# The second FFN's weight blocks cast from f32 in token tiles 0 and 1, and their bf16 copies stored in tile 1

## The chip, the cores and the metric

The kernel runs on the 8 cores of one Trainium2 chip. The metric is the device time of the slowest core in microseconds (us). All 8 cores run the same program on different tokens: each core has 2048 tokens of one sequence and the 128 before them (the halo, called H or -1 in the code). There is no exchange between cores; every core reads all weights from HBM by itself.

## The reference

One layer of a decoder, in f32, on x of 2 x 8192 tokens and 1024 channels:

```python
x = x + 0.5 * swiglu(rmsnorm(x, ffn1_norm[l]), ffn1_w_gate[l], ffn1_w_up[l], ffn1_w_down[l])
h = rmsnorm(x, mix_norm[l])
proj = h @ w_in[l]
glu_a, glu_b, q, k, v, g_conv, g_attn = jnp.split(proj, bounds, axis=-1)
conv_out = conformer_conv_branch(glu_a, glu_b, conv_dw_w[l], conv_dw_b[l],
...
attn_out = sliding_window_gqa_sinks(q, k, v, attn_sinks[l]) @ attn_w_o[l]
...
x = x + merged @ w_out[l]
x = x + 0.5 * swiglu(rmsnorm(x, ffn2_norm[l]), ffn2_w_gate[l], ffn2_w_up[l], ffn2_w_down[l])
```

`swiglu(x, wg, wu, wd)` is `(silu(x @ wg) * (x @ wu)) @ wd` with a hidden width of 2816. The conv branch is a gate, a causal depthwise convolution of width 31, a layer norm, a swish and a projection. The attention is grouped (16 query heads, 4 key heads) over a window of 128. The change touches only how the weights of the last line reach the core, not what is computed.

## The kernel before, in words

**Tiles and steps.** A core's 2048 tokens are cut into four tiles of 512 (t = 0 to 3), and the halo goes with tile 0. The work of a tile is a row of steps, each named by a tuple: `("gu", f, t, b)` is hidden chunk b (0 to 21) of FFN f's gate and up products (16 matmuls), `("dn", f, t, dc)` is output chunk dc (0 to 7) of its down product (22 matmuls); f is 0 for the first FFN and 1 for the second. The mixer's steps are `kv`, `q`, `glu`, `uin` and `conv` (the depthwise convolution on TensorE; `uin` loads its shifted input RR back from HBM, where `glu` put it through `ush`), `at` (the attention of one unit, 16 a tile, run as a pipeline over steps k: scores at k, softmax on the other engines, transposes three steps on, the product with V four steps on), `lns`, `lnb`, `lna` (the layer norm), `gin`, `gout` and `wo`.

**Order.** `schedule()` (before L180) merges two streams, the mixer of all tiles and the FFNs in the order `FFNS`, by a table of costs. So the second FFN's tile t runs woven into the mixer's tile t + 1: `gu(1, 0, ..)` and `dn(1, 0, ..)` stand among the mixer's steps of tile 1, `gu(1, 1, ..)` and `dn(1, 1, ..)` among those of tile 2. In this text the stretch from `gu(1, 0, 0)` to the first step of the first FFN's tile 2 is called stage 1, and that from `gu(1, 1, 0)` to the first step of the first FFN's tile 3 stage 2. The two hold nearly the same steps, one tile apart.

**Weights.** Weights are used in blocks: a block `("A", n)` is 128 x 2048 elements (512 KB in bf16), `("D", n)` 128 x 1408 (352 KB), `("W", n)` the convolution's. The second FFN has 22 A blocks (A 56 to A 77) and 16 D blocks (D 16 to D 31), 38 in all. SBUF holds 8 slots of them (`ws`, NW = 8). A tile needs every block once, so all of them pass through the slots once a tile. In tile 0 a block comes from the f32 weights (`wall`, `wd`, `w2`) with a DMA of POOL that casts; once it is used for the first time, SP stores the bf16 slot to a scratch tensor in HBM (`wac`, `wdc`). In tiles 1 to 3 SP loads that copy, by a plain bf16 DMA. `Plan` (L288) gives each block its slot and lists, by step, which blocks are fetched (`fetch`) and which are stored (`keep`):

```python
            self.fetch.setdefault(0 if m is None else min(last[m] + (1 if self.blocks[m][0] else 2), first[n]), []).append(n)
            if t == 0:
                self.keep.setdefault(first[n], []).append(n)
```

m is the block that held the slot before. The fetch stands one step behind m's last use, and two where m is a block of tile 0.

**Queues and waits.** Each engine walks the same row of steps and does its part of each; what it has to wait for holds up everything behind it in its own program. In `pool_program` and `sp_program` the fetches of a step stand ahead of the step's own work. A fetch goes through `slot_free` (L587): it waits for the last matmul that reads m, and, where m has been stored, for the store to land. In `sp_program` the stores of a step stand behind its work, and each waits for its block to land (`landed`, L571). POOL's own work in the at steps is a copy of the sinks into S, which the row maximum on DVE waits for, and Pr, the normalised probabilities, which TensorE's transposes wait for; in `dn` and `wo` it adds the squares for the next norm, in `q` and `kv` the rotary's halves, in `conv` the sums for the layer norm. SP has besides its fetches and stores the `ush` store, the RR loads (four a convolution chunk), the X loads and the stores of the output.

**Lines.** TensorE's FFN and projection matmuls are recorded at L617, the down product's at L650, the norm sums at L628 and L635, the convolution's at L688, the scores' at L705, the transposes' at L715, the products with V at L726, wo's at L749. POOL's fetches are L1065, S L1117, Pr L1123, the squares' sums L1076. SP's fetches are L1150, RR L1187, stores L1196, X loads L1161.

Of the kernel before, what the change touches and what calls it, by code (L numbers as in the profile page):

```python
# [180 lines left out]
    return out  # L181


def unit(w):

    return w // UNITS, w % UNITS // 4, w % 4 // 2, w % 2
# [100 lines left out]
class Plan:  # L287


    def __init__(self, steps):  # L290
        self.banks, self.tm, self.qb, self.ws = Ring(), Ring(), Ring(), Ring()
        at = {st: i for i, st in enumerate(steps)}
        self.blocks, self.block_of, self.last_group, self.fetch, self.keep = [], {}, [], {}, {}
        first, last = [], []
        for i, st in enumerate(steps):
            for name, choice, blocks, done in groups(st):
                self.banks.give(name, choice, i, at[done])
                if name[0] in ("k", "q"):
                    self.qb.give(name, range(3), i, at[done])
                t = max(st[2] if st[0] in ("gu", "dn") else st[1], 0)  # L300
                for b in blocks:
                    if (t, b) not in self.block_of:
                        self.block_of[t, b] = len(self.blocks)
                        self.blocks.append((t, b))
                        first.append(i), last.append(i), self.last_group.append(name)
                    n = self.block_of[t, b]
                    last[n], self.last_group[n] = i, name
            for name, done in temps(st):
                self.tm.give(name, range(NTM), i, at[done])
        for n, (t, b) in enumerate(self.blocks):  # L310
            self.ws.give(n, range(NW), first[n], last[n])
            m = self.ws.before[n]
            self.fetch.setdefault(0 if m is None else min(last[m] + (1 if self.blocks[m][0] else 2), first[n]), []).append(n)
            if t == 0:
                self.keep.setdefault(first[n], []).append(n)
        self.glus = {st[1:]: i for i, st in enumerate(s for s in steps if s[0] == "glu")}

# [38 lines left out]
def build_nc():  # L356
# [18 lines left out]
    plan = Plan(steps)  # L375

    with ExitStack() as es:
# [192 lines left out]

        def landed(n):  # L571

            y = (wl if plan.blocks[n][0] == 0 else wc)[plan.ws.slot[n]]
            return y, y.of(n)

        def source(key, copy):
# [477 lines left out]
        def pool_program(pool):  # L1054
            tt = pool.e.tensor_tensor
            for i, st in enumerate(steps):
                for n in plan.fetch.get(i, ()):
                    t, key = plan.blocks[n]
                    if t == 0:
                        slot_free(pool, n)  # L1060
                        if n == 2:
                            for c in range(8):
                                pool.wait_ge(xl[c], xl[c].of(0, c))
                        y = wl[plan.ws.slot[n]]
                        pool.e.dma_start(out=slot(n), in_=source(key, False)).then_inc(y.h, y.mark(n))  # L1065
# [72 lines left out]
        def sp_program(sp):  # L1138
            dma = sp.e.dma_start
            dma(out=misc[:], in_=misc_d).then_inc(k_misc.h, k_misc.mark(0))  # L1140
            for i, st in enumerate(steps):
                for n in plan.fetch.get(i, ()):
                    t, key = plan.blocks[n]
                    if t:
                        slot_free(sp, n)
                        m = plan.block_of[0, key]
                        y = wk[plan.ws.slot[m]]
                        sp.wait_ge(y, y.of(m))
                        y = wc[plan.ws.slot[n]]
                        dma(out=slot(n), in_=source(key, True)).then_inc(y.h, y.mark(n))  # L1150
                kind, t = st[0], st[-1]
                if kind == "xload":
                    if t == H:
                        dma(out=Xh, in_=xT_d[:, 0:HALO].rearrange("(c p) t -> p c t", p=128)).then_inc(xhl.h, xhl.mark(0))
                    else:
                        b0 = HALO + t * NT
                        for c in range(8):
                            if t or c % 2 == 0:
                                y = xl[8 * (t % 2) + c]
                                sp.wait_ge(ol[c], ol[c].of(t - 2, c))  # L1160
                                dma(out=X[t % 2][:, c, :], in_=xT_d[128 * c:128 * c + 128, b0:b0 + NT]).then_inc(y.h, y.mark(t, c))  # L1161
                elif kind == "pos":
                    if t == H:
                        dma(out=cos_h.bitcast(I32), in_=pos_d[:, 0:HALO]).then_inc(poshl.h, poshl.mark(0))
                    else:
                        sp.wait_ge(r2, r2.of("q", t - 1, 7))
                        dma(out=cos_t[:].bitcast(I32), in_=pos_d[:, HALO + t * NT:HALO + t * NT + NT]).then_inc(posl.h, posl.mark(t))
                elif kind == "glu":
                    t, cc = st[1:]
                    sp.wait_ge(uk, uk.of(t, cc))  # L1170
                    u, N = plan.glus[t, cc], width(t)
                    b0 = 0 if t == H else HALO + t * NT
                    dma(out=ush_d[cc][:, b0:b0 + N], in_=uT[:, u % 3, 0:N]).then_inc(ul[u % 3].h, ul[u % 3].mark(u))
                elif kind == "uin":
                    t, cc = st[1:]
                    y = rl[cc % NRR]
                    if t == 0:
                        u = plan.glus[H, cc]
                        sp.wait_ge(ul[u % 3], ul[u % 3].of(u))
                        sp.wait_ge(mm, mm.of("dn", 0, H, 7))  # L1180
                    u = plan.glus[t, cc]
                    sp.wait_ge(ul[u % 3], ul[u % 3].of(u))
                    last = [c for c in range(8) if c % NRR == cc % NRR][-1]
                    sp.wait_ge(mm, mm.of("cv", t, cc - NRR) if cc >= NRR else mm.of("cv", t - 1, last))
                    b0 = HALO + t * NT - 31
                    for k in range(4):
                        dma(out=RR[32 * k:32 * k + 32, cc % NRR, :, :],  # L1187
                            in_=ush_d[cc][:, b0 + k:b0 + k + RW].rearrange("(g c) t -> c g t", g=4)).then_inc(y.h, y.mark(t, cc, k))
                elif kind == "n4x":
                    for c in range(8):  # L1190
                        sp.wait_ge(outk, outk.of(t, c))
                        dma(out=outT_d[128 * c:128 * c + 128, t * NT:t * NT + NT], in_=X[t % 2][:, c, :]).then_inc(ol[c].h, ol[c].mark(t, c))
                for n in plan.keep.get(i, ()):
                    sp.wait_ge(*landed(n))
                    y = wk[plan.ws.slot[n]]
                    dma(out=source(plan.blocks[n][1], True), in_=slot(n)).then_inc(y.h, y.mark(n))  # L1196
# [138 lines left out]
```

## Time and profile before

| what | us |
|---|---|
| median of the 2 timed runs | 1784.79 |
| the two runs | 1777.22 and 1792.37 |
| the profiled execution, its own time | 1779.51 |
| its span, first to last instruction, slowest core (core 5) | 1778.5 |
| spans of the 8 cores | 1761.5 to 1778.5 |
| busy TensorE matmul, core 5 | 1644.8 |
| busy DVE, ACT, POOL | 842.4, 624.5, 517.4 |

The span is one execution on core 5; times inside it count from its first instruction. "PE" is TensorE's matmuls, "PEclk" the share of TensorE's full clock that was granted, "DMA share" the mean busy share of the core's 16 DMA engines, q0 the queue of the DMAs that POOL issues and q1 that of SP's.

### The profile page before, as it was taken

To read this page: it belongs to the slowest core of one execution; us is meant where nothing else is said; L and a number is where in the kernel's file an instruction comes from. 1 tells how busy PE (TensorE), PEld (TensorE's weight loads), DVE (VectorE), ACT (ScalarE), POOL (GpSimd) and SP (SyncE) were. 2 spreads that over 40 slices of the span, in tenths; PEclk is the share of its full clock that TensorE was granted. 3 is DMA by queue.
4 is the path that set the end of the run, shared out by engine and by line. 5 is a ranking of instruction groups with operands and counts; after the bars stand their busy time and mean duration, and the time that the engine had idled before them with its cause. 6 is when DMAs were issued, how large, how long until landed. Compare 5 with 4: busy or idle time off the path is not lost.

```text
span 1778.5 us, 28513 instructions; the slowest of 8 cores (1761.5 to 1778.5 us)
## 1 busy us (share of the span) xinstructions
PE 1644.8 (92%) x9316; PEld 755.2 (42%) x9316; DVE 842.4 (47%) x1337; ACT 624.5 (35%) x1278; POOL 517.4 (29%) x508
## 2 busy tenths in 40 slices
PE   4998897998877989999999999999999999899996
PEld 1654443444323434444444444444444444344443
DVE  2443543666124556733335466634345567613432
ACT  3212323555112246533212256543212256522211
POOL 1113131635231255622102235523002244513001
PEclk9999998999997999999999999999999999899998
DMA  9999979834996799995445485374445495344532
GB/s 190 211 239 207 231 174 197 230 129 99 221 223 171 200 227 221 215 261 209 153 123 189 132 213 146 122 263 151 144 131 182 133 226 124 128 135 151 169 126 96
DMA packets 118110, 315.32 MB, mean 177 GB/s; under 512 B 14544, under 2 KB 36304, under 8 KB 117968
## 3 DMA queue, kind: packets, MB, share of 16 engines
q1 hardware_dynamic: 100400, 257.68, 46.5%
q0 software_dynamic: 16848, 54.73, 20.0%
q8 instruction: 80, 1.31, 0.3%
q10 hardware_dynamic: 720, 1.09, 0.2%
q14 instruction: 62, 0.51, 0.1%
HBM read 300.80 MB, written 67.37 MB: 207 GB/s over the span
## 4 chain that ended last, share of the span: by engine, by line
PE 69%; DMA 17%; DVE 5%; issue 3%; ACT 3%; SPq 2%; POOL 2%; DVEq 0%; ACTq 0%; POOLq 0%
PE ps L617 47%; PE ps L650 14%; DMA wac<-ws 6%; DMA ws<-wall 3%; DMA wdc<-ws 3%; PE ps L749 2%; DMA ws<-wd 2%; PE ps L688 2%; DMA X<-xT 2%; PE ps L715 1%; DVE sm L1019 1%; DMA ush<-uT 1%; SPq L1187 1%; PE ps L726 1%; PE ps L705 1%
## 5 line engine op out<-in xcount | busy, mean ns | idle before, releaser
L617 PE MATMUL ps<-xnF,ws 128*128 128x512 bf16 x2816 | 640.2, 384 | 21.5 <-DVE xnF L931 8.6
L617 PEld LDWEIGHTS ps<-xnF,ws 128*128 128x128 bf16 x2816 | 273.0, 98 | 371.9 <-issue 64.7
L617 PE MATMUL ps<-xnM,ws 128*128 128x512 bf16 x1344 | 311.6, 384 | 12.0 <-DVE cvo L998 5.6
L650 PE MATMUL ps<-Hb,ws 128*128 128x512 bf16 x1408 | 311.2, 380 | 7.8 <-DMA ws<-wd 7.0
L942 DVE SCALAR_TENSOR_TENSOR tm<-tm,ps 128x512 f32<-128x512 f32 (+1 forms) x198 | 127.2, 643 | 270.8 <-ACT tm L803 268.6
L803 ACT ACTIVATE tm<-ps 128x512 f32<-128x512 f32 (+1 forms) x198 | 110.9, 560 | 361.1 <-PE ps L617 354.9
L650 PEld LDWEIGHTS ps<-Hb,ws 128*128 128x128 bf16 x1408 | 136.2, 98 | 174.7 <-issue 16.0
L617 PEld LDWEIGHTS ps<-xnM,ws 128*128 128x128 bf16 x1344 | 129.9, 99 | 176.0 <-issue 31.1
L1076 POOL TENSOR_TENSOR accF<-accF,tm 128x512 f32<-128x512 f32 x56 | 73.6, 1314 | 409.6 <-ACT tm L771 402.1
L1123 POOL TENSOR_TENSOR Pr<-S,sm 128x1024 bf16<-128x1024 f32 x64 | 123.0, 1922 | 142.0 <-DVE sm L1006 122.6
L945 DVE SCALAR_TENSOR_TENSOR Hb<-tm,ps 128x512 bf16<-128x512 f32 x176 | 121.1, 688 | 54.1 <-PE ps L617 48.8
L862 ACT ACTIVATE S<-S,sm 128x257 f32<-128x257 f32 x256 | 126.4, 498 | 3.9 <-DVE sm L1021 3.9
L771 ACT ACTIVATE tm<-X 128x512 f32<-128x512 f32 x84 | 52.5, 628 | 195.7 <-DVE X L950 162.4
L950 DVE SCALAR_TENSOR_TENSOR X<-ps,X 128x512 f32<-128x512 f32 x64 | 43.7, 688 | 161.4 <-PE ps L650 161.2
L1051 DVE SCALAR_TENSOR_TENSOR tm<-tm,ps 128x512 f32<-128x512 f32 x64 | 43.6, 687 | 148.4 <-PE ps L617 148.4
L1065 POOL DMA_DIRECT2D ws<-wall x78 | 43.0, 554 | 236.5 <-PE ps L617 128.7
L1019 DVE TENSOR_REDUCE sm<-S 128x4 f32<-128x1028 f32 x64 | 78.3, 1224 | 41.6 <-POOL S L1117 32.6
L891 ACT ACTIVATE tm<-ps,hcols_sb 128x512 f32<-128x512 f32 x64 | 43.4, 686 | 137.5 <-PE ps L617 137.4
L1135 POOL TENSOR_TENSOR cvo<-tm 128x512 bf16<-128x512 f32 x32 | 41.1, 1286 | 159.5 <-DVE tm L1051 159.5
L1015 DVE TENSOR_TENSOR S<-ps,masks_sb 128x512 f32<-128x512 f32 x128 | 80.7, 672 | 0.0
L688 PE MATMUL ps<-RR,ws 128*32 128x512 bf16 x1024 | 62.8, 388 | 8.4 <-DMA RR<-ush 8.4
L617 PE MATMUL ps<-cT,ws 128*128 128x512 bf16 x256 | 61.6, 384 | 7.5 <-DMA ws<-wall 7.5
(132 smaller groups left out, 1517.8 us busy)
## 6 DMA issues: line engine op xcount, KB each, us to landing
ws<-wac SPq DMA_DIRECT2D x246, 512.0 KB, 4.2
wac<-ws SPq DMA_DIRECT2D x82, 512.0 KB, 11.8
ws<-wall POOLq DMA_DIRECT2D x78, 512.0 KB, 14.4
ws<-wdc SPq DMA_DIRECT2D x96, 352.0 KB, 3.1
RR<-ush SPq DMA_DIRECT2D x128, 135.0 KB, 5.7
ws<-wd POOLq DMA_DIRECT2D x32, 352.0 KB, 12.4
wdc<-ws SPq DMA_DIRECT2D x32, 352.0 KB, 9.0
outT<-X SPq DMA_DIRECT2D x32, 256.0 KB, 4.8
```

Of the source, the lines that this page charges most:

```text
L617: m = mul(p[:, 0:N], lhsT=w[:, c, sub * 128:sub * 128 + 128], rhs=rhs[:, c, 0:N], start=c == 0, stop=c == 7)
L650: m = mul(p[:, 0:N], lhsT=w[:, j, :], rhs=h[:, fc, 0:N], start=fc == 0, stop=fc == NFC - 1)
L688: m = mul(p[32 * g:32 * g + 32, :], lhsT=w[:, cc % 2, g, 32 * j:32 * j + 32], rhs=RR[:, cc % NRR, g, 4 * j:4 * j + NT], start=j == 0, stop ...
L771: f_(out=out[:, 0:N], in_=src, func=AF.Square).then_inc(sq.h, sq.mark(*name))
L803: f_(out=out[:, 0:N], in_=bank("g", f, t, b)[:, 0:N], func=AF.Tanh, scale=0.5).then_inc(th.h, th.mark(f, t, b))
L862: f_(out=S[:, u % 3, h, 0:257], in_=S[:, u % 3, h, 0:257], func=AF.Exp, scale=0.125, bias=sm[:, u % 4, 1, h:h + 1], accum_out=sm[:, u % 4, ...
L942: stt(out=y[:, 0:N], in0=y[:, 0:N], scalar=1.0, in1=bank("g", f, t, b)[:, 0:N], op0=ALU.add, op1=ALU.mult).then_inc(gs.h, gs.mark(f, t, b))
L945: stt(out=h_of(t)[:, b, 0:N], in0=y[:, 0:N], scalar=0.5, in1=bank("u", f, t, b)[:, 0:N], op0=ALU.mult, op1=ALU.mult).then_inc(hk.h, hk.mar ...
L1015: tt(out=S[:, w % 3, 2 * e:2 * e + 2, 0:256], in0=bank("sc", w, e)[:, :].rearrange("p (h k) -> p h k", h=2), in1=masks[:, var:var + 1, :]. ...
L1019: dve.e.tensor_reduce(out=sm[:, w % 4, 0, :], in_=S[:, w % 3, :, 0:257], axis=AX.X, op=ALU.max).then_inc(mx.h, mx.mark(w))
L1076: tt(out=a[:, 0:N], in0=a[:, 0:N], in1=tile("sq", *st)[:, 0:N], op=ALU.add).then_inc(ak.h, ak.mark(*st))
L1123: tt(out=Pr[:, u % 2, :, :], in0=S[:, u % 3, :, 0:256], in1=sm[:, u % 4, 3, :].rearrange("p (h k) -> p h k", k=1).to_broadcast([128, 4, 256]),
```

## The change

A function `kept_at(key)` names the tile whose blocks are stored: 1 for the second FFN's (A 56 and up, D 16 and up), 0 for all others. Four places ask it. `Plan` lists the store at that tile. `pool_program` fetches every block up to and including that tile from the f32 weights, with a cast; `sp_program` fetches only those behind it, and waits for the store of that tile's block. `landed` takes the semaphore of the engine that fetched.

```diff
+def kept_at(key):
+
+    return 1 if key[0] == "A" and key[1] >= 56 or key[0] == "D" and key[1] >= 16 else 0
...
-            if t == 0:
+            if t == kept_at(b):
                 self.keep.setdefault(first[n], []).append(n)
...
-            y = (wl if plan.blocks[n][0] == 0 else wc)[plan.ws.slot[n]]
+            t, key = plan.blocks[n]
+            y = (wl if t <= kept_at(key) else wc)[plan.ws.slot[n]]
...
-                    if t == 0:
+                    if t <= kept_at(key):
                         slot_free(pool, n)
...
-                    if t:
+                    if t > kept_at(key):
                         slot_free(sp, n)
-                        m = plan.block_of[0, key]
+                        m = plan.block_of[kept_at(key), key]
```

So 38 casting loads are added on POOL's queue in tile 1, in place of 38 bf16 loads on SP's, and 38 stores move from tile 0 to tile 1. Tiles 2 and 3 are as before. The steps, the slots and the step at which each block is fetched stay the same. Lines of the changed kernel are 6 higher in these programs (L1071 for L1065, L1156 for L1150, L1202 for L1196, L1193 for L1187).

**SP in stage 1**, from the last `ush` of the mixer's tile 1 on. Here `wac<-ws` and `wdc<-ws` are stores, `ws<-wac` fetches, `RR<-ush` the convolution's input. Before:

```order
L1173 DMA ush<-uT 128x512
L1187 DMA RR<-ush 32x4x540 x4
L1196 DMA wac<-ws 128x2048
L1187 DMA RR<-ush 32x4x540 x4
L1196 DMA wac<-ws 128x2048 x11
L1196 DMA wdc<-ws 128x1408 x10
```

and after:

```order
L1179 DMA ush<-uT 128x512
L1193 DMA RR<-ush 32x4x540 x8
L1156 DMA ws<-wac 128x2048 x10
```

The stores are gone from the row, and with them SP's waits for blocks to land.

**SP in stage 2**, the same place one tile on. Before:

```order
L1173 DMA ush<-uT 128x512
L1150 DMA ws<-wac 128x2048
L1187 DMA RR<-ush 32x4x540 x4
L1150 DMA ws<-wac 128x2048
L1187 DMA RR<-ush 32x4x540 x4
L1150 DMA ws<-wac 128x2048 x3
L1150 DMA ws<-wdc 128x1408 x16
L1150 DMA ws<-wac 128x2048 x10
```

and after:

```order
L1179 DMA ush<-uT 128x512
L1193 DMA RR<-ush 32x4x540 x4
L1202 DMA wac<-ws 128x2048
L1193 DMA RR<-ush 32x4x540 x4
L1202 DMA wac<-ws 128x2048 x9
L1202 DMA wdc<-ws 128x1408 x10
L1156 DMA ws<-wac 128x2048 x2
```

The fetches of the second FFN have left SP, and the stores stand where they stood in stage 1 before.

**POOL in stage 2**, from the rotary sums of q to the first at steps. Before:

```order
L1095 TENSOR_TENSOR qa<-tm 128x512 x8
L1117 COPY S<-sink_sb 128x4 x3
L1123 TENSOR_TENSOR Pr<-S,sm 128x1024
L1117 COPY S<-sink_sb 128x4
L1123 TENSOR_TENSOR Pr<-S,sm 128x1024
```

and after:

```order
L1071 DMA ws<-wall 128x2048
L1101 TENSOR_TENSOR qa<-tm 128x512 x2
L1071 DMA ws<-wall 128x2048
L1101 TENSOR_TENSOR qa<-tm 128x512 x3
L1123 COPY S<-sink_sb 128x4 x3
L1129 TENSOR_TENSOR Pr<-S,sm 128x1024
L1071 DMA ws<-wall 128x2048
L1123 COPY S<-sink_sb 128x4
L1129 TENSOR_TENSOR Pr<-S,sm 128x1024
```

A fetch, with its wait for the slot, now stands ahead of the sink copy and of Pr in at steps.

## Rows read from the trace of the kernel before

**Rows 1.** The page: busy time of TensorE's matmuls, share of the span, instructions.

```profile
PE 1644.8 (92%) x9316; PEld 755.2 (42%) x9316; DVE 842.4 (47%) x1337; ACT 624.5 (35%) x1278; POOL 517.4 (29%) x508
```

**Rows 2.** Timeline of TensorE, at the bounds of stages 1 and 2.

```profile
547.77 0.38 PE L617 MATMUL ps<-xnF,ws 128*128 128x512 bf16 x1 [2.09 <-DVE xnF L931]
...
832.15 3.62 PE L617 MATMUL ps<-xnF,ws 128*128 128x512 bf16 x16
...
960.78 3.62 PE L617 MATMUL ps<-xnF,ws 128*128 128x512 bf16 x16
...
1224.63 3.62 PE L617 MATMUL ps<-xnF,ws 128*128 128x512 bf16 x16
```

**Rows 3.** Windows: stretch, length, engines' busy us; then PEclk, DMA share, GB/s.

```profile
547.00:832.00 285.00, 270.14 (x1560) 119.91 (x1561) 161.11 (x241) 121.58 (x260) 110.96 (x113) 0.97 0.85 217
960.00:1225.00 265.00, 262.93 (x1569) 119.53 (x1568) 148.64 (x235) 123.10 (x262) 94.76 (x81) 1.00 0.57 173
...
640.00:670.00 30.00, 25.12 (x218) 10.83 (x216) 17.93 (x30) 15.20 (x44) 21.20 (x23) 0.89 1.05 218
1040.00:1075.00 35.00, 35.00 (x328) 15.63 (x327) 22.64 (x39) 19.99 (x55) 17.91 (x16) 1.00 0.91 221
...
549.00:557.00 8.00, 7.31 (x17) 2.28 (x18) 4.36 (x7) 1.88 (x2) 0.00 (x0) 0.57 0.01 3
658.00:667.00 9.00, 5.61 (x40) 2.14 (x41) 4.39 (x8) 2.75 (x8) 4.73 (x6) 0.62 1.05 222
808.00:814.00 6.00, 5.32 (x16) 1.90 (x16) 0.57 (x1) 5.45 (x8) 0.00 (x0) 0.72 0.96 387
```

**Rows 4.** TensorE's waits in stage 1 (547 to 832): total us, times, longest.

```profile
PE ps L688 <- DMA RR<-ush: 5.8, 2, 4.3
PE ps L617 <- DVE xnF L931: 2.9, 4, 2.1
PE ps L650 <- DMA ws<-wd: 2.4, 2, 1.6
PE ps L628 <- ACT xnF L789: 1.6, 6, 0.3
...
PE ps L715 <- POOL Pr L1123: 0.6, 1, 0.6
```

**Rows 5.** DMA in stage 1: queues' shares of 16 engines, issues, us to landing.

```profile
q1 hardware_dynamic: 18836, 46.33, 52.5%
q0 software_dynamic: 4864, 15.07, 32.4%
...
ws<-wall POOLq DMA_DIRECT2D x17, 512.0 KB, 10.9
ws<-wd POOLq DMA_DIRECT2D x16, 352.0 KB, 11.2
...
X<-xT SPq DMA_DIRECT2D x8, 256.0 KB, 11.6
```

**Rows 6.** DMA in stage 2 (960 to 1225), the same view.

```profile
q1 hardware_dynamic: 18635, 45.50, 57.0%
...
RR<-ush SPq DMA_DIRECT2D x32, 135.0 KB, 5.1
...
X<-xT SPq DMA_DIRECT2D x8, 256.0 KB, 7.2
```

**Rows 7.** DMA from 450 to 510, where only casting loads and stores run.

```profile
q0 software_dynamic: 1805, 6.57, 74.1%
q1 hardware_dynamic: 1800, 6.52, 28.8%
...
wac<-ws SPq DMA_DIRECT2D x12, 512.0 KB, 12.2
```

**Rows 8.** Timeline of POOL in stage 1: start, us, what [idle before, releaser].

```profile
639.59 1.12 POOL L1065 DMA_DIRECT2D ws<-wall  x2 [9.10 <-DMA wac<-ws]
```

**Rows 9.** Timelines in stage 2: POOL's Pr, and the transposes that read it.

```profile
1077.54 1.89 POOL L1123 TENSOR_TENSOR Pr<-S,sm 128x1024 bf16<-128x1024 f32 x1 [0.31 <-DVE sm L1006]
...
1082.73 0.62 PE L715 MATMUL ps<-ident_sb,Pr 128*128 128x128 bf16 x8
```

## The prediction, made blind

> **What bounds the kernel now.** I read the page first. TensorE's matmuls fill 92% of the span and no other engine half of it [rows 1], so the end is set by TensorE, and a change of weight traffic counts only where TensorE waits for it or where its clock falls after such a wait. Then I looked for a place that shows what the traffic costs. The kernel offers one by itself: stages 1 and 2 hold nearly the same steps, but stage 1 has casting loads and stores for the second FFN's blocks and stage 2 has bf16 loads alone. TensorE starts stage 1 at 547.8 and leaves it at 832.2, 284.4 us; it starts stage 2 at 960.8 and leaves it at 1224.6, 263.8 us [rows 2]. The difference, 20.6 us, is the most that this traffic costs there. The windows say the same in other words: a DMA share of 0.85 and a mean clock of 0.97 in stage 1, against 0.57 and 1.00 in stage 2, where TensorE is busy 262.9 us of 265 [rows 3].
>
> The waits split the 20.6 us. In stage 1 TensorE waits 5.8 us for the convolution's input RR, 2.4 us for D blocks, 1.6 us for squares of a late X and 0.6 us for Pr [rows 4]; together 10.4 us. Another 2.9 us are for xnF [rows 4], at the very start of the stage. The rest is the clock. In three short windows the granted clock is 0.57 over 8 us, 0.62 over 9 us and 0.72 over 6 us [rows 3], which is the lower level of 1.2 GHz for part of each; the loss is 8 x 0.43 = 3.4, 9 x 0.38 = 3.4 and 6 x 0.28 = 1.7 us. The second stands behind the 4.3 us wait for RR, the third behind the X waits, the first behind the wait for the norm between the mixer of tile 0 and stage 1. Sum: 10.4 + 2.9 + 8.5 = 21.8 us, against 20.6 measured.
>
> The norm wait and the first fall of the clock come from the end of tile 0's mixer, whose blocks are cast and stored after the change as before. They stay: 2.9 + 3.4 = 6.3 us. What stores and loads of the second FFN can be charged with is 10.4 + 3.4 + 1.7 = 15.5 us.
>
> **Price of one block.** In stage 1 q0 is 32.4% of 16 engines over 285 us, 92 us, for 17 A and 16 D blocks [rows 5]. A D block is 0.69 of an A block, so this is 28 A blocks and 3.3 us each. From 450 to 510 the stores have q1 nearly alone: 28.8% of 60 us is 17.3 us for 12 stores [rows 7], 1.44 us each. A bf16 load of the same bytes is not separable in any row; I take 1.5 us for it, an estimate from the store's 1.44.
>
> **Stage 1, the part that loses its stores.** 22 A and 16 D stores go, 33 A blocks' worth, 33 x 1.44 = 48 us of DMA time. The stage's DMA time falls from 0.85 x 285 = 242 to 194 us, a share of about 0.71 of 275. SP no longer waits for blocks to land, nor POOL for stores: the 9.1 us for which POOL stood before the fetch at 639.6 [rows 8] are gone. That wait pushed the loads into a burst and is, I think, why RR came late in the window from 658 to 667 [rows 3, 4]. But the casting loads themselves stay on POOL, and between 640 and 670 the DMA share is 1.05 [rows 3] with hardly a store in it. So of the RR waits and the clock behind them (5.8 + 3.4 = 9.2 us) I take half, 4.6 us. The D waits (2.4), Pr (0.6) and the X part (1.6 + 1.7) stand behind the stores directly: SP stores 16 D blocks, then its fetches wait for them, then come output and X. I count all of it, 6.3 us. Gain: 4.6 + 6.3 = 10.9 us. Bounds: nothing, if the loads alone keep RR and D late, to 15.5 us.
>
> **Stage 2, the part that gains loads and stores.** 28 A blocks' worth of fetches fall inside its window (the first five A blocks are fetched just ahead of it). bf16 loads go, 28 x 1.5 = 42 us; casting loads come, 28 x 3.3 = 92 us; 33 stores come, 48 us. DMA time is now 57.0% of 265 = 151 us [rows 6], and becomes 151 - 42 + 92 + 48 = 249 us, a share of 0.94. That is what stage 1 has now (242 us), in a shorter stretch. So I expect what stage 1 shows, 15.5 us, less 1.5 us for the first of the two RR waits, which came from SP standing behind a store ahead of that load; in stage 2 the order puts no such store there. The window in which RR is loaded, 1040 to 1075, already has a share of 0.91 with bf16 loads alone [rows 3], which is why I take the other RR wait in full.
>
> POOL adds something of its own. In stage 2 a fetch stands one step behind the slot's last use, not two, and ahead of S and Pr in the at steps. Where the slot's last block has been stored in these very steps, POOL now waits for the store. Stage 1 shows such a wait at 9.1 us [rows 8]. Behind it are the sink copy (for DVE's maximum) and Pr; Pr ends at 1077.54 + 1.89 = 1079.4 and is read at 1082.7 [rows 9], so the slack is 3.3 us, and the issue itself takes 0.56 us of it (1.12 us for two [rows 8]). Two places, the at steps behind gu 11 and behind gu 12 to 13, have a store that can be late. I take 3 us for both; bounds are nothing (all within the slack) and 2 x (9.1 - 3.3) = 11.6 us. Cost of stage 2: 15.5 - 1.5 + 3 = 17.0 us; bounds 3 us (only the D and Pr items), 15.5 + 11.6 = 27 us. If the loads' cover goes altogether, nothing limits it but the DMA time itself: 249 us still fit into 264.
>
> **The sum.** 1779.5 (the profiled execution's own time) - 10.9 + 17.0 = 1785.6 us. Tiles 2 and 3 are untouched and have no wait for weights to lose. The median of the runs shown is 1784.8, 5.3 us above the profiled execution; the two runs lie 15 us apart, so a difference of 6 us is well inside what they scatter. About 2% is what a measurement of this kernel can tell from no change, here 35.7 us either way.
>
> **Two rules of the Trainium skill, weighed.** The loads leave SP's queue for POOL's, which might look like relief for SP. The row says no: from 450 to 510 the two queues take 74.1% + 28.8% = 103% of the same 16 engines [rows 7]. "DMA: Bandwidth & Descriptors", Issuing engines are not separate DMA queues, says the same and draws the consequence: issuing from several engines saves only the issuer's time. By that rule the move is worth SP's issue time and nothing in stage 2's DMA sum. "HBM Reference", Specifications, gives about 358 GB/s per core when both cores of a pair stream; a casting load reads 1.05 MB, an estimate of 2.9 us by that page against my 3.3 us from the row. With 2.9 us stage 2's DMA time would be 238 us and not 249, and the result the same within a microsecond or two.
>
> **The rivals.**
> Rival 1, slower: POOL's program becomes the bound in stage 2. Its place is the at pipeline; the price is the wait for stores beyond the 3.3 us of slack, and it decides from the moment at which stores take the 12.2 us that they take in a saturated stretch [rows 7] at most at steps. At 16 at steps with 3 us lost at half of them it costs 24 us over what the rest costs: 1779.5 - 5 + 14 + 24 = 1812.5 us. For it: the slack is small at every at step. Against it: stage 1 has the same kind of fetch in its at steps and lost 0.6 us to Pr in all [rows 4].
> Rival 2, faster: only stage 1's pile of loads and stores behind the mixer's own is costly. Stage 2 starts from an idle queue, its first loads come early, and its 249 us of DMA hide in 264. Then the 15.5 us of stage 1 come back and stage 2 pays 4 us: 1768 us. For it: the X loads are 11.6 us in one stage and 7.2 us in the other [rows 5, 6], so much is queueing. Against it: RR's window at a share of 0.91 [rows 3].
> Rival 3: nothing moves, as the gain and the cost are the same waits one tile on: 1780 us. It lies inside the forecast's range.
>
> **How the numbers follow.** Forecast with rival 3, a net cost of 0 to 17 us: 0.62. Rival 2: 0.22. Rival 1: 0.16. The range runs from 1769 (rival 2's end, nearly) to 1804 (stage 1's gain of 5, stage 2's cost of 27, and a few us of the runs' own scatter) and leaves out about 2 in 10. More than 2% slower needs 35.7 us, beyond rival 1's price, 0.04; more than 2% faster needs more than all that stage 1 loses, 0.01; within 2% 0.95.
>
> **What would show it.** In the profile after, stage 1 should be 270 to 278 us with a DMA share near 0.7 and no wait for D blocks; stage 2 275 to 288 us with a share near 0.9, waits of TensorE for RR and D blocks, a fall of the clock, and POOL waiting for stores ahead of its fetches. It would be wrong if stage 2 stayed at 264 us (rival 2), if TensorE's waits for Pr in stage 2 came to over 10 us (rival 1), or if stage 1 kept its 284 us. The stretch behind 1225 should keep its length.

## The result, and the profile after

The changed kernel takes a median of 1797.9 us over 17 runs, the kernel before 1783.65 over 16 runs on the same chips. The ratio is 1.0085, 95% interval [1.0062, 1.0109]: 15.2 us slower (11.1 to 19.4), inside the 2% and inside the range, but not the 6.1 us that the sum gave. Some executions of any kernel on this chip fall into a slower state, one die at a lower clock; the medians are over all runs, the ratio over the fast ones alone. The profiled execution took 1795.58 us, with a span of 1794.5 us on core 7, its slowest.

One core's span mixes the change with the scatter of that core's other stretches. So I read four stretches on all 8 cores of each trace, by the first matmul of the step at each bound, and take the median over the cores (lowest and highest in brackets). In two cores of every trace 171 of the 9316 matmul records are missing, about one in 10.8 us; there a step cannot be found by counting records, and I found it by the order of the lines:

| us | start to `gin` of tile 0 | to stage 1 | stage 1 | stage 2 |
|---|---|---|---|---|
| before | 437.3 (428.8 to 441.4) | 107.3 | 279.7 (276.1 to 284.4) | 263.8 (263.8 to 263.9) |
| after | 434.7 (430.2 to 442.3) | 107.3 | 267.7 (267.1 to 270.2) | 289.3 (281.3 to 293.8) |

Stage 1 gains 12.0 us, stage 2 costs 25.5; together +13.5, inside the measured 11.1 to 19.4. The core shown ahead of the prediction, with 284.4 us [rows 2], was the slowest of the eight in stage 1.

TensorE's timeline of core 7 after, at the bounds of the two stages, answers to [rows 2]; columns are start, duration, what, and the idle time before it with its releaser:

```profile
548.66 2.57 PE L623 MATMUL ps<-xnF,ws 128*128 128x512 bf16 x4 [2.09 <-DVE xnF L937]
...
818.88 3.40 PE L623 MATMUL ps<-xnF,ws 128*128 128x512 bf16 x15
...
947.51 2.75 PE L623 MATMUL ps<-xnF,ws 128*128 128x512 bf16 x12
...
1238.52 3.62 PE L623 MATMUL ps<-xnF,ws 128*128 128x512 bf16 x16
```

Stage 1 is 818.9 - 548.7 = 270.2 us, stage 2 1238.5 - 947.5 = 291.0. Behind stage 2 there are 1794.5 - 1238.5 = 556.0 us, and before there were 1778.5 - 1224.6 = 553.9: that part kept its length. Windows of the same core answer to [rows 3]; columns are the stretch, its length, busy us of PE, PEld, DVE, ACT and POOL, then PEclk, DMA share and GB/s:

```profile
548.00:819.00 271.00, 266.13 (x1561) 119.26 (x1562) 160.55 (x241) 121.25 (x260) 110.75 (x113) 0.98 0.71 166
...
947.00:1239.00 292.00, 270.24 (x1569) 120.83 (x1567) 153.70 (x235) 123.76 (x262) 112.27 (x114) 0.96 0.88 222
...
1042.00:1050.00 8.00, 3.70 (x40) 1.84 (x44) 4.05 (x7) 3.01 (x11) 4.17 (x6) 0.57 0.75 124
...
1083.00:1091.00 8.00, 4.09 (x44) 1.93 (x44) 4.40 (x8) 3.39 (x11) 5.98 (x7) 0.57 1.06 296
...
1213.00:1221.00 8.00, 7.04 (x18) 2.42 (x19) 0.69 (x1) 5.11 (x8) 0.00 (x0) 0.57 0.90 324
```

They split the cost cleanly. Length less busy time is TensorE's idle time: in stage 2 it was 265 - 262.9 = 2.1 us [rows 3] and is 292 - 270.2 = 21.8, so 19.7 us were added. Busy time for the same 1569 matmuls rose from 262.9 to 270.2, 7.3 us: matmuls that ran at a lower clock. 19.7 + 7.3 = 27.0 us. What TensorE waited for in stage 2 (947 to 1239; total us, times, longest) answers to [rows 4] one tile on:

```profile
PE ps L721 <- POOL Pr L1129: 14.0, 2, 7.9
PE ps L623 <- DVE tm L948: 2.6, 3, 1.6
PE ps L682 <- ACT qb L847: 2.4, 2, 1.8
PE ps L634 <- ACT xnF L795: 2.1, 5, 0.7
```

No row of it is RR or a D block, and none is on the other seven cores. The 14.0 us are for Pr, twice; on all eight cores there are two waits for it, of 11.1 to 16.7 us together. The chain of work that ended last shows the first of the two places (start, duration, what):

```profile
1024.95 6.39 DMA wac<-ws
1031.41 0.32 SPq L1156
...
1035.21 7.77 DMA wac<-ws
...
1043.51 0.10 POOL ws L1071
...
1044.10 0.20 POOL S L1123
1044.30 1.86 POOL Pr L1129
...
1046.30 1.01 PE ps L721 x8
```

SP stands at a fetch of its own until an earlier store has landed (1024.95 + 6.39 = 1031.3), loads RR, and issues the store of the next slot at 1035.2. POOL wants to fetch into that slot in the next step and stands until the store has landed; behind that fetch in its program are the sink copy S and Pr; TensorE's transposes wait for Pr. POOL's own timeline has the length of it (in brackets the idle time before, and its releaser):

```profile
1006.13 0.57 POOL L1071 DMA_DIRECT2D ws<-wall  x1 [1.00 <-DMA wac<-ws]
...
1043.51 0.59 POOL L1071 DMA_DIRECT2D ws<-wall  x1 [16.10 <-DMA wac<-ws]
1044.10 0.20 POOL L1123 COPY S<-sink_sb 128x4 f32<-128x4 f32 x1
1044.25 1.90 POOL L1129 TENSOR_TENSOR Pr<-S,sm 128x1024 bf16<-128x1024 f32 x1
...
1084.13 0.59 POOL L1071 DMA_DIRECT2D ws<-wall  x1 [8.94 <-DMA wac<-ws]
```

The block that is stored at 1035.2 is the one fetched at 1006.1. It had been in its slot for some 20 us, but SP stores it only where its program has the block's first use, and POOL's next fetch stands one step behind that. TensorE's last matmul on the block ended at 1031.8, so 11.2 us of POOL's wait are the store's. TensorE's timeline at both places:

```profile
1046.30 1.01 PE L721 MATMUL ps<-ident_sb,Pr 128*128 128x128 bf16 x8 [7.94 <-POOL Pr L1129]
...
1054.35 0.62 PE L721 MATMUL ps<-ident_sb,Pr 128*128 128x128 bf16 x8
...
1086.91 1.01 PE L721 MATMUL ps<-ident_sb,Pr 128*128 128x128 bf16 x8 [6.03 <-POOL Pr L1129]
```

Eight transposes take 1.01 us behind each wait and 0.62 at 1054. That is the clock, at a granted 0.57 in the windows around both waits. The second place is of another kind: there SP had issued the store 3 us before POOL reached its fetch, and the store took long.

```profile
1072.21 11.39 DMA wac<-ws
```

On POOL, waits for stores in stage 2 sum to far more than the 9.1 us of [rows 8], most of them harmless because nothing urgent stood behind (total, times, longest):

```profile
POOL ws L1071 <- DMA wac<-ws: 67.7, 7, 16.4
```

The DMA queues in stage 2 (947 to 1239) answer to [rows 6]; columns are packets, MB and share of 16 engines, then issues, size of one and us to landing:

```profile
q1 hardware_dynamic: 19440, 48.47, 52.2%
q0 software_dynamic: 5165, 16.17, 35.2%
...
RR<-ush SPq DMA_DIRECT2D x32, 135.0 KB, 6.4
...
X<-xT SPq DMA_DIRECT2D x8, 256.0 KB, 9.6
```

RR needs 6.4 us to land where it needed 5.1, and X 9.6 where it needed 7.2, but RR is never late.

### The profile page after: what moved, and what is told of

Read it like the earlier page. It is cut to its first block, busy times and chain, and to the rows that moved or that the text cites. A ratio compares the mean times of both kernels' runs of the same rounds, so it can differ in the third digit from the quotient of the medians.

```text
span 1794.5 us, 28515 instructions; the slowest of 8 cores (1767.8 to 1794.5 us)
## 1 busy us (share of the span) xinstructions
PE 1652.1 (92%) x9316; PEld 757.0 (42%) x9316; DVE 846.8 (47%) x1337; ACT 625.2 (35%) x1278; POOL 537.5 (30%) x546
## 4 chain that ended last, share of the span: by engine, by line
PE 66%; DMA 21%; DVE 4%; issue 3%; SPq 2%; ACT 2%; POOL 1%; DVEq 0%; ACTq 0%; POOLq 0%
PE ps L623 43%; PE ps L656 14%; DMA wac<-ws 10%; DMA ws<-wall 5%; DMA wdc<-ws 2%; PE ps L694 2%; PE ps L755 2%; DMA X<-xT 1%; DMA ws<-wd 1%; PE ps L721 1%; PE ps L732 1%; PE ps L711 1%; SPq L1193 1%; DVE sm L1025 1%; DVE X L943 1%
## 5 line engine op out<-in xcount | busy, mean ns | idle before, releaser
L623 PE MATMUL ps<-xnM,ws 128*128 128x512 bf16 x1344 | 307.9, 381 | 9.0 <-DMA ws<-wall 5.4
L948 DVE SCALAR_TENSOR_TENSOR tm<-tm,ps 128x512 f32<-128x512 f32 (+1 forms) x198 | 127.2, 642 | 270.2 <-ACT tm L809 268.1
L1071 POOL DMA_DIRECT2D ws<-wall x100 | 55.5, 557 | 295.7 <-DMA wac<-ws 157.1
## 6 DMA issues: line engine op xcount, KB each, us to landing
wac<-ws SPq DMA_DIRECT2D x82, 512.0 KB, 10.8
```

The lines of the kernel that those rows point to most:

```text
L623: m = mul(p[:, 0:N], lhsT=w[:, c, sub * 128:sub * 128 + 128], rhs=rhs[:, c, 0:N], start=c == 0, stop=c == 7)
L948: stt(out=y[:, 0:N], in0=y[:, 0:N], scalar=1.0, in1=bank("g", f, t, b)[:, 0:N], op0=ALU.add, op1=ALU.mult).then_inc(gs.h, gs.mark(f, t, b))
```

## The experiments

All twelve kernels compute the same layer; e3 and e6 store the second FFN's blocks twice, the same data into the same place. Three theories were at stake, here in the order in which they were formed. First, the wait: what costs is POOL standing at a fetch ahead of S and Pr. Second, the traffic: what costs is that casting loads and stores fill the DMA engines in stage 2. Third, from the second group on, the store's place: a store that SP issues at a block's first use, long after the block has landed, is what makes POOL and SP wait. The third contains the first and says why the wait is so long.

Medians over the 8 cores of one profiled execution each, and the ratio to the kernel before in its own comparison, with its 95% interval:

| us | to `gin` | to stage 1 | stage 1 | stage 2 | ratio |
|---|---|---|---|---|---|
| before | 437.3 | 107.3 | 279.7 | 263.8 | |
| after | 434.7 | 107.3 | 267.7 | 289.3 | 1.0085 [1.0062, 1.0109] |
| e1 | 440.8 | 109.1 | 268.3 | 279.5 | 1.0030 [1.0010, 1.0049] |
| e2 | 440.0 | 107.7 | 281.4 | 266.0 | 1.0026 [1.0007, 1.0044] |
| e3 | 439.9 | 109.4 | 283.6 | 287.1 | 1.0143 [1.0109, 1.0177] |
| e4 | 442.7 | 108.9 | 268.0 | 279.6 | 1.0031 [1.0014, 1.0048] |
| e5 | 441.3 | 109.5 | 268.3 | 275.0 | 1.0022 [1.0002, 1.0042] |
| e6 | 441.4 | 109.0 | 280.8 | 263.8 | 1.0016 [0.9981, 1.0051] |
| e7 | 424.0 | 106.4 | 284.6 | 263.8 | 0.9931 [0.9914, 0.9948] |
| e8 | 440.1 | 108.2 | 276.8 | 268.6 | 1.0001 [0.9988, 1.0014] |
| e9 | 427.0 | 105.6 | 278.7 | 263.8 | 0.9911 [0.9881, 0.9942] |
| e10 | 425.1 | 106.8 | 268.4 | 276.8 | 0.9905 [0.9871, 0.9939] |
| e11 | 426.1 | 106.2 | 278.0 | 263.8 | 0.9873 [0.9846, 0.9900] |
| e12 | 425.5 | 97.0 | 282.5 | 263.8 | 0.9878 [0.9849, 0.9906] |

Where a kernel has the same code up to `gin`, that column still scatters by 8 us between traces (434.7 to 442.7), so single stages are the sharper measure. The ratio is of whole executions, each by its slowest core, and may differ from the sum of the stages by a few us.

### e1 and e4: the fetch moved off the place ahead of Pr

e1 puts the fetch two steps behind the slot's last use wherever the slot's last block was stored:

```diff
-... min(last[m] + (1 if self.blocks[m][0] else 2), first[n])
+... min(last[m] + (2 if self.blocks[m][0] <= kept_at(self.blocks[m][1]) else 1), first[n])
```

> The changed kernel, but the fetch stands two steps behind the slot's last use wherever the slot's last block was stored (so in tile 1's stage too), not one. Theory A (POOL, in program order, waits at a fetch ahead of the sink copy and Pr for a store that SP issues only at the block's first use, and the attention behind it is late): TensorE's waits for Pr in stage 2 fall from 14 us to under 4, stage 2 from 291 to 268-276 us, the time 0.7-1.3% below the changed kernel's, so 0.995-1.002 of the kernel before. Theory B (the DMA engines at a share of 0.88 make everything in stage 2 late): stage 2 stays within 5 us of 291 and the time near 1.008.

e4 leaves the step alone and lets POOL do its own work of tile 2's `at` steps before their fetches:

```diff
+                behind = i > 0 and st[0] == "at" and st[1] == 2
+                if not behind:
+                    fetches(i)
...
+                if behind:
+                    fetches(i)
```

> The changed kernel, but in the at steps of the mixer's tile 2 POOL issues its fetches behind the step's own work (sink copy, Pr), not ahead of it; DMA traffic is the same. Theory A: waits for Pr in stage 2 under 4 us, stage 2 266-278 us, the time 0.995-1.002 of before. Theory B: stage 2 stays within 5 us of 291.

TensorE's waits for Pr in stage 2 fell from 14.0 us to 0.8 in e1 and 1.0 in e4, and the stage from 289.3 to 279.5 and 279.6. In e1 (core 3, 960 to 1235):

```profile
PE ps L694 <- DMA RR<-ush: 3.6, 3, 2.0
PE ps L682 <- ACT qb L847: 3.2, 2, 2.5
PE ps L623 <- DVE tm L948: 2.8, 3, 1.8
PE ps L656 <- DMA ws<-wd: 2.7, 2, 1.8
```

The wait for Pr is real and costs about 10 us, by two edits that have nothing else in common. But neither theory's numbers held: I had given 268 to 276 us for the stage in e1 and 266 to 278 in e4 by the first, over 286 by the second; the ratios, 1.0030 and 1.0031, lie just above the 1.002 of the first. Some 16 us over the 263.8 of before are left, and RR, which nobody waited for in the changed kernel, is late now in both (e4: 7.2 us), D blocks in e1. Taking away one wait let the load reach the next one.

### e2 and e3: the casting loads alone, the stores alone

e2 is the changed kernel, but stores in tile 0 as before. e3 is the kernel before, and stores the second FFN's blocks in tile 1 a second time. First e2's edit, against the changed kernel:

```diff
-            if t == kept_at(b):
+            if t == 0:
...
-                        m = plan.block_of[kept_at(key), key]
+                        m = plan.block_of[0, key]
```

> The casting loads alone: the second FFN's copies are stored in tile 0 as in the kernel before, but tile 1 still casts from f32, so stage 2 has casting loads on POOL and no store. Theory A: no store to wait for, so stage 2 is 264-268 us with under 1 us of Pr waits, stage 1 as in the kernel before (276-285 us), the time 1.000-1.003 of before. Theory B: the loads are two thirds of the added DMA time, so stage 2 is over 275 us and the time 1.006-1.012.

And e3's, against the kernel before, with `kept_at` as in the change:

```diff
-            if t == 0:
+            if t <= kept_at(b):
...
-                        m = plan.block_of[0, key]
+                        m = plan.block_of[min(t - 1, kept_at(key)), key]
```

> The stores alone: the kernel before (bf16 loads by SP in tile 1), with the second FFN's blocks stored a second time in tile 1, to the same place. Stage 1 as before. Theory A: POOL has no fetch in stage 2, so no wait for Pr; SP waits for its own stores, which may cost RR a few us: stage 2 264-272 us, the time 1.000-1.005. Theory B: a third of the added DMA time, stage 2 270-275 us.

Here e3's loads in tile 1 are bf16, as before; only the stores are added to stage 2. The casting loads alone cost stage 2 about 2 us (266.0 against 263.8), as the first theory had it. The stores alone cost 23.3 us (287.1), above what either theory gave (264 to 272 and 270 to 275 us), and the ratio, 1.0143, above the 1.000 to 1.005 of the first. So nearly all of the cost comes with the stores, although they are the smaller traffic. That the two add up to the change's 25.5 us proves less than it seems, as the waits are not the same ones. In e3 (core 7) the window of stage 2 has

```profile
966.00:1257.00 291.00, 270.52 (x1567) 120.65 (x1565) 148.64 (x234) 124.20 (x262) 94.76 (x81) 0.96 0.73 218
```

a DMA share of 0.73, less than stage 1 before. And POOL fetches nothing there, so the wait is not POOL's. It is SP's (963 to 1250; what SP waits for at its fetches: total, times, longest):

```profile
SPq L357 <- DMA wac<-ws: 118.4, 22, 8.0
SPq L357 <- DMA wdc<-ws: 38.0, 16, 6.2
```

SP stands 156 us before its own stores, and its other work comes late: TensorE waits for norms of a late X and for RR.

```profile
PE ps L633 <- ACT xnF L794: 9.1, 4, 6.7
PE ps L693 <- DMA RR<-ush: 6.9, 3, 3.6
```

This gave the third theory.

### e5 and e6: the stores earlier

`soon` puts a store three fifths of the way from the block's fetch to its first use, instead of at the first use. e5 does so in the changed kernel for the stores of tile 1, e6 in e3:

```diff
+            at_step = 0 if m is None else min(last[m] + (1 if self.blocks[m][0] else 2), first[n])
+            soon = at_step + (3 * (first[n] - at_step) + 4) // 5
...
-                self.keep.setdefault(first[n], []).append(n)
+                self.keep.setdefault(soon if t else first[n], []).append(n)
```

> The changed kernel, but in tile 1 SP's store of a block stands three fifths of the way from its fetch to its first use, not at the first use; loads, stores and bytes are the same. Theory C (what costs in stage 2 is that the store is issued only at the first use, one step ahead of the next fetch into the slot, so that POOL and SP both wait for it in program order): Pr waits under 3 us, RR and X waits halved, stage 2 from about 290 to 268-276 us, the time 0.993-1.000 of before. Theory D (the traffic itself: DMA share 0.88): stage 2 stays over 280 us, the time 1.002 or more, as in the run with fetches two steps behind.

> The kernel with the stores done a second time in tile 1 (bf16 loads), but those stores stand three fifths of the way from fetch to first use. Same bytes as the run with stores at the first use, whose stage 2 was 287 us against 264 us of before. Theory C: stage 2 falls to 266-273 us and the time to 1.000-1.006. Theory D: stage 2 stays over 282 us and the time near 1.014.

e6 is the clearest run of all. With the same 38 stores and the same bytes in stage 2 as e3, the stage takes 263.8 us on the median, and 263.8 to 263.9 on every core, as without any store; even the third theory had given 266 to 273. Its window and SP's waits (core 3):

```profile
965.00:1230.00 265.00, 262.93 (x1569) 119.51 (x1568) 148.61 (x235) 123.11 (x262) 94.78 (x81) 1.00 0.79 239
```

```profile
SPq L359 <- PE ps L624: 114.9, 40, 5.6
SPq L359 <- DMA wdc<-ws: 8.7, 6, 4.1
SPq L359 <- DMA wac<-ws: 3.4, 4, 1.3
```

SP's waits for its own stores are 12.1 us instead of 156.4; it now waits for TensorE to leave the slot, which is what it should wait for. The DMA share is higher than in e3 (0.79), as the same traffic runs in a shorter stretch, and TensorE is busy 262.93 us, to the hundredth what it was before [rows 3]. With bf16 loads beside it, the traffic of the stores costs nothing measurable; their place in SP's program costs 23.3 us.

e5 brings stage 2 of the changed kernel from 289.3 to 275.0, within the 268 to 276 of the third theory, with casting loads and stores all there; the ratio, 1.0022, is not in that theory's 0.993 to 1.000. What is left, 11.2 us over before, has a wait of another kind (core 2, 940 to 1235):

```profile
PE ps L696 <- DMA RR<-ush: 7.1, 2, 5.4
```

RR is late on all eight cores, by 5.7 to 8.7 us. The DMA share on core 2 is 0.93. Loads alone cost 2 us (e2), early stores alone 0 (e6), both 11 (e5): together they crowd RR. That the traffic theory holds for this remainder is argued from the share and the sums; no run thins the traffic out with the order kept.

### e7, e9 and e12: tile 0's stores in the kernel before

The same wait exists in the kernel before at the end of tile 0's mixer. e7 is the kernel before with early stores in tile 0. e9 leaves the second FFN's stores where they were. e12 is e9 with POOL's own work of tile 0's `wo` steps ahead of their fetches.

```diff
-                self.keep.setdefault(first[n], []).append(n)
+                self.keep.setdefault(soon, []).append(n)
```

> The kernel before with all of tile 0's stores three fifths of the way from fetch to first use. Theory C: stage 1 falls from 280 to 268-275 us, the stretch from gin to stage 1 may gain a few us, the time 0.988-0.996. Theory D: stage 1 over 277 us, the time 0.998-1.002.

```diff
+                self.keep.setdefault(first[n] if b[0] == "A" and b[1] >= 56 or b[0] == "D" and b[1] >= 16 else soon, []).append(n)
```

> The kernel before with tile 0's stores three fifths of the way from fetch to first use, except those of the second FFN, which stay at the first use. In the run with all of them early the stretch up to the mixer's gin steps came 14 us sooner and stage 1 took 5 us more, with RR late. Theory C (an early store helps where its block has landed by then, and hurts where SP waits for the landing ahead of RR): the first 14 us stay, stage 1 returns to 280 us, the time 0.989-0.993 of before. Rival: stage 1's RR waits come with the earlier start and not with the stores' place, so stage 1 stays at 285 us and the time at 0.993.

```diff
+                behind = st[:2] == ("wo", 0)
+                if not behind:
+                    fetches(i)
...
+                if behind:
+                    fetches(i)
```

> As the run with early stores but for the second FFN's, and in the wo steps of tile 0 POOL issues its fetches behind the step's own sum of squares, not ahead of it. TensorE waits 12 to 13 us there for POOL's sum (the norm of the second FFN), while POOL stands 10 us before a fetch for a store. Theory A, in that place: the wait falls to under 6 us, and the stretch from gin to stage 1 from 108 to 98-103 us, the time 0.982-0.989. Rival: POOL's sum waits for the squares on ACT, or the wait only moves to the next norm, and the stretch stays within 3 us of 108.

e7 gained 13.3 us ahead of `gin` and is the first kernel below before, 0.9931. But stage 1 became 4.9 us longer, where I had given 268 to 275 us: missed. In its stage 1 (core 2) SP stands for blocks to land,

```profile
SPq L354 <- DMA ws<-wd: 60.5, 16, 7.5
SPq L354 <- DMA ws<-wall: 26.0, 5, 14.3
```

against 35.8 and 30.5 us in the same rows of before. Three fifths of the way is too early where the queue is as full as there: the store then waits for its block, and RR behind it in SP's program is late by 7 to 13 us, where before had 1.1 to 6.6 over its cores. e9, with those stores back at the first use, has stage 1 at 278.7 again and keeps 10.3 us ahead of `gin`; of the two it was the theory, not its rival (the earlier start), that held.

e12 is about a wait that before has, too, in the stretch ahead of stage 1: POOL's squares stand behind a fetch. First before's POOL timeline, then what TensorE waits for in before (430 to 548) and in e12 (425 to 540):

```profile
539.92 0.57 POOL L1065 DMA_DIRECT2D ws<-wall  x1 [9.91 <-DMA wac<-ws]
540.51 1.27 POOL L1076 TENSOR_TENSOR lnB<-lnB,tm 128x512 f32<-128x512 f32 x1
```

```profile
PE ps L635 <- POOL lnB L1076: 13.2, 1, 13.2
```

```profile
PE ps L637 <- POOL lnB L1084: 3.1, 1, 3.1
```

The stretch fell from 105.6 (e9) to 97.0 us, a little below the 98 to 103 expected. Stage 1 gave 3.8 us of it back (282.5 against 278.7), and the ratio, 0.9878, is not told apart from e9's 0.9911 by the intervals.

### e8, e10 and e11: parts of the change, with early stores

e8 applies the change to the D blocks alone. e10 is the changed kernel with all stores early. e11 is e8 with every store early but those of the second FFN that are still in tile 0.

```diff
-    return 1 if key[0] == "A" and key[1] >= 56 or key[0] == "D" and key[1] >= 16 else 0
+    return 1 if key[0] == "D" and key[1] >= 16 else 0
```

> The change for the 16 down blocks (D 16 to 31) only; the 22 gate and up blocks are stored in tile 0 as before. No store then stands in stage 2's attention steps up to step 10 or so. Both theories: no Pr waits over 2 us in stage 2. Theory C: stage 2 266-272 us, stage 1 273-280 us, the time 0.998-1.003. Theory D: costs in proportion to bytes, a third of the change's cost and gain: stage 2 about 273 us, the time 1.002-1.005.

> The changed kernel with every store (tile 0's and tile 1's) three fifths of the way from fetch to first use. If the parts add: 14 us sooner at gin, stage 1 at 268 us (12 less than before), stage 2 at 274-277 us (10 to 13 more): 0.990-0.993 of before. Rival: casting loads and early stores together crowd stage 2 as theory D has it, and stage 2 is at 280 us or more.

> The change for the 16 down blocks only, with tile 1's stores of them early, and tile 0's early but for the second FFN's gate and up blocks. If the parts add: 14 us sooner at gin, stage 1 at 276 us, stage 2 at 264-267 us: 0.987-0.991 of before, faster than both kernels and than the run with all stores of tile 0 early (0.993).

e8 gains 2.9 us in stage 1 and pays 4.8 in stage 2; its ratio, 1.0001 [0.9988, 1.0014], says no difference. e10 agrees with parts that add: `gin` at 425.1 as in e7, stage 1 at 268.4 as after the change, stage 2 at 276.8, inside the 274 to 277 expected and near e5's 275.0. But its cores lie far apart there, from 272.9 to 285.1, with RR late by 6.2 to 15.5 us, so that the rival's 280 is not far off. e11 keeps the early start (426.1), gains 1.7 us in stage 1 (278.0) and pays nothing in stage 2 (263.8). With 0.9873 and 0.9878, e11 and e12 are 1.2 to 1.3% below the kernel before, and so below the changed kernel too. The two edits touch different places and could be joined; that was not tried.

## Why the prediction came out as it did

**Stage 1's gain: near the sum, by terms that differ.** 10.9 us were predicted, 12.0 measured; 270 to 278 us on the page's core, 270.2 there; a DMA share of 0.71, 0.71. One part was too cautious and another too bold: the waits for RR went altogether, of which I had counted half. The D waits were to go, and 1.6 of 2.4 us stayed on this core. That the sum came so near is in part luck, as the two parts miss in opposite ways.

```profile
PE ps L623 <- DVE xnF L937: 2.1, 1, 2.1
PE ps L656 <- DMA ws<-wd: 1.6, 2, 1.1
```

**Stage 2's cost: 17.0 predicted, 25.5 measured.** It is also above the 275 to 288 us that were named as the sign (289.3, and 291.0 on the page's core). The term that failed is the last one, "I take 3 us for both". At exactly the two places that the prediction named, TensorE waited 7.94 and 6.03 us, 14.0 in all, more than the bound of 11.6. The bound took its 9.1 us from stage 1 [rows 8], where the fetch stands two steps behind the last use. Here it stands one step behind, so POOL reached it at 1027.4, some 8 us before SP had even issued the store, and waited 16.1 us. At the second place the store took 11.4 us to land, and POOL waited 8.9. The prediction says itself that the fetch stands one step behind, and yet takes the price from a row where it stands two. For the same reason the 20.6 us between the stages were not "the most that this traffic costs".

**The terms for RR did not come.** 4.3 us and 3.4 us of clock for the second RR wait were taken in full, on the strength of a DMA share of 0.91 [rows 3]. There was no wait for RR on any core. Nor was there one for D blocks, for which the 15.5 us held 2.4. The share was 0.88 where 0.94 was expected, the DMA time 0.88 x 292 = 257 us where 249 was, so the traffic was sized nearly right. These errors point opposite ways: 11.0 us more for Pr, 7.7 less for RR and its clock, 2.4 less for D. That the whole, 15.2 us where the sum gave 6.1, lay inside the range is owed in part to that. The 7.1 us of waits for DVE's tm, ACT's qb and xnF in the rows above, where before had 2.1 us of idle time in all, were no term of the sum but for 1.6 us of X; and the falls of the clock stand behind Pr instead of RR, so the clock's part was paid after all.

**The clock was weighed wrongly.** I took the whole window times the missing share, 8 x 0.43 = 3.4 us. In the windows behind the two Pr waits TensorE is busy 3.70 and 4.09 of 8 us, the rest is the wait itself, already counted. Busy time times the missing share gives (3.70 + 4.09 + 7.04) x 0.43 = 6.4 us for the three windows, against 7.3 us by which busy time grew; whole windows would give 10.3. In stage 1 before, the same way gives 3.1 + 2.1 + 1.5 = 6.7 us from [rows 3] against 270.1 - 262.9 = 7.2, where I had 8.5.

**The rivals.** Rival 1 gave over 10 us for Pr as the sign that the forecast is wrong, and 14.0 came. Its mechanism was the right one for the largest part of the cost, its size was not: it spoke of eight late places at 3 us, and there were two at 7. e1 and e4 show that those waits cost about 10 us. Rival 2, that the traffic hides in stage 2, was wrong of this kernel and right of the stores beside bf16 loads: with their place mended they cost nothing measurable (e6). Rival 3 is ruled out by the interval, which lies above 1.

**What the order of engines does.** POOL's fetch, S and Pr start within 0.8 us of each other behind the wait, in the order of the program. The Trainium skill, "PSUM — Partial Sum Buffer", Engine vs sequencer instructions, says that the queues of ScalarE, VectorE and GpSimd are strict FIFO. The rows at 1043.51 to 1044.25 agree: nothing behind the standing fetch got past it. By the Trainium skill, "DMA: Bandwidth & Descriptors", Issuing engines are not separate DMA queues, the move to POOL's queue saves issue time only. The rows are in keeping with it: q0 and q1 together take 87.4% of the same 16 engines in stage 2 of the changed kernel, and e2, in which the loads moved and the stores did not, gained nothing there (266.0 against 263.8). But e2's loads also carry more bytes; no run moves a load alone.

**What stays open.** Why RR was on time in the changed kernel and late in e1, e4 and e5 is only argued: the stall before Pr holds the whole row of steps back, RR's use with it, while its load goes on. How much of the remaining 16 us of e1 and e4 is the clock was not separated.

## What to carry to other kernels

Where a slot must be stored before it is used again, put the store where its data has landed, not where it is first used, and see what stands behind the next fetch in the issuing engine's program: 38 stores cost 23.3 us in one place and nothing measurable in another. Too early is a cost too (e7). Price a new wait from the issue time of what releases it, read at the place itself, rather than from a similar wait whose distance in steps is another. And count a low clock by busy time, since idle time at a low clock is already counted as a wait.

## What the runs showed of the hardware that was not expected

Two cores of each trace seem to run the same matmuls 2% slower: in 100 us with hardly any idle time, core 0 of before shows 454 matmuls (870 to 970) and core 5 shows 464 (850 to 950), both at a granted clock of 1.00.

They are not slower; records are missing. The down product of 8 x 22 = 176 matmuls, first on core 0, then on core 5:

```profile
919.95 38.15 PE L650 MATMUL ps<-Hb,ws 128*128 128x512 bf16 x173
```

```profile
922.80 38.15 PE L650 MATMUL ps<-Hb,ws 128*128 128x512 bf16 x176
```

Both take 38.15 us, and from the norm's matmul ahead of that product to the one behind it core 0 takes 961.39 - 850.03 = 111.36 us and core 5 964.24 - 852.87 = 111.37. A stage whose bounds are found by counting records comes out at 270.1 us on such a core and at 263.8 once the records are placed. Where counts differ between cores, compare the length of a run of matmuls that is known from the program, not the mean of one.

What is left is how even the cores are: in before, e6, e7, e9, e11 and e12 stage 2 takes 263.8 or 263.9 us on all eight cores.
